# Strassen's seven products for the up and down projections of a two-layer FFN trunk on eight cores

### What is the reference?

```python
D_MODEL = 2048; D_FF = 11 * D_MODEL // 4          # 5632
for l in range(2):
    ...                                            # mixer: four branches, gates, w_o
    h, st = causal_dwconv(rmsnorm(x, norm_ffn[l]) @ ffn_up[l], past_ffn[l], ffn_dw[l])
    h_g, h_v = jnp.split(h, 2, axis=-1)
    x = x + (jax.nn.silu(h_g) * h_v) @ ffn_down[l]
y = rmsnorm(x, norm_final)
```

### What was edited?

Two output tiles and two halves of the contraction form a 2x2 block of weights (a11, a12, a21, a22), two halves of the contraction and two groups of 512 tokens a 2x2 block of inputs. Seven products of half the depth replace eight. Five of them use sums or differences of weight blocks, which are formed on the core for each pair of output tiles: three by GpSimd, two by VectorE. The sums of the inputs are formed once per layer (up, by VectorE in `scaled`, from the block input read again from DRAM and scaled by norm weight and norm factor) or once per half (down, by GpSimd in `value_sums`). ScalarE copies two products out of PSUM, VectorE combines all of them. The 81 remaining token columns, and 4 of 22 weight tiles per half of the down projection, are computed plainly. The first 6 up pairs of each layer (`NPLAIN`) also stay plain; 38 pairs per layer are in the new form. The FFN is run in two halves: 22 up pairs, 8 down pairs, 22 up pairs, 8 down pairs; the residual is stored after the first half and loaded again for the second. A down product has depth 9 (7 in the second half of the second layer). Weight buffers hold one pair each, three in rotation, and the buffer of a sum is used again for the next pair. `XS` is the scaled input, `EX` and `EP` the sums of inputs, `xd` the residual tiles, which lie over `HB` and `CV`.

```diff
+            + [("U", l, u) for u in range(22, 44)] + [("D", l, 1, p) for p in range(8)] for l in range(2)]
+    RBUF = {w: (i % 3 if l == 0 or i >= 19 else (2 - i) % 3) for l in range(2) for i, w in enumerate(MIXW[l])}
...
+    NPLAIN = 6
...
+    def weight_sum(w, i):
+
+        n = depth(w)
+        v = raw(w)
+        a11, a12, a21, a22 = v[:, 0, 0:n, :], v[:, 0, n:2 * n, :], v[:, 1, 0:n, :], v[:, 1, n:2 * n, :]
+        out = summed(w, i)
+        return {1: (out, a11, a22, ALU.add), 2: (out, a21, a22, ALU.add), 5: (out, a11, a12, ALU.add),
+                6: (out, a21, a11, ALU.subtract), 7: (out, a12, a22, ALU.subtract)}[i]
...
+    def before(w):
+
+        q = QIDX[w]
+        return FFNW[w[1]][q - 1] if q > NPLAIN else FFNW[0][59] if w[1] else None
...
+            def halves(w, lo, hi, ex, n_all, tail):
+
+                n = depth(w)
+                v = raw(w)
...
+                ps = pslot("34", w, bank=0)
+                product(ps[:, 0:512], lambda k: v[:, 0, k, :], lambda k: lo(k)[:, 512:1024], True, "m3")
+                product(ps[:, 512:1024], lambda k: v[:, 1, n + k, :], lambda k: hi(k)[:, 0:512], True, "m4")
+                a = qslot("a", w, bank=2)
+                e.wait_ge(s.pool_done, at["sw1", w])
+                product(a, lambda k: summed(w, 1)[:, k, :], lambda k: ex(0, k), True, "m1")
+                f = qslot("f", w, bank=0)
+                e.wait_ge(s.pool_done, at["sw7", w])
+                product(f, lambda k: summed(w, 7)[:, k, :], lambda k: ex(2, k), alone, "m7")
+                g = qslot("g", w, bank=1)
+                e.wait_ge(s.pool_done, at["sw6", w])
+                product(g, lambda k: summed(w, 6)[:, k, :], lambda k: ex(1, k), alone, "m6")
+                if alone:
+                    at["fg", w] = P.n
+                else:
...
+                    plain(f, 0, lambda k: tail(k)[:, 0:512], False, "f")
...
+                    plain(ps[:, 0:512], 0, lambda k: tail(k)[:, 512:1024], True, "pl12")
+                    plain(ps[:, 512:1024], 1, lambda k: tail(k)[:, 0:512], True, "pl")
+                ps = pslot("52", w, bank=1)
+                e.wait_ge(s.dve_done, at["sw5", w])
+                product(ps[:, 0:512], lambda k: summed(w, 5)[:, k, :], lambda k: hi(k)[:, 512:1024], True, "m5")
+                e.wait_ge(s.dve_done, at["sw2", w])
+                product(ps[:, 512:1024], lambda k: summed(w, 2)[:, k, :], lambda k: lo(k)[:, 0:512], True, "m2")
+                t = qslot("h", w, bank=3)
+                for x in range(2):
+                    for k in range(n_all):
+                        i = e.matmul(t[:, 81 * x:81 * x + 81], v[:, x, k, :], tail(k)[:, 1024:T] if w[0] == "D"
+                                     else XT_[:, k, 0:81], start=k == 0, stop=k == n_all - 1)
+                P.done(i, "h", w)
...
+                    halves(("U", l, u), lambda k: XS[:, k, :], lambda k: XS[:, 8 + k, :],
+                           lambda i, k: EX[8 * i + k], 16, None)
...
+                        if u > NPLAIN:
+                            swish(u - 1)
+                        e.wait_ge(s.dve_done, at["cv", l, 2 * u - 1])
+                    e.wait_ge(s.pe_done, at["m4", w])
+                    A.done(act(out=HB_B, in_=pp("34", w).rearrange("p (x t) -> p x t", x=2), func=AF.Copy), "34", w)
+                    free_p("34", w)
+                    history(2 * u)
...
+                    e.wait_ge(s.dve_done, at["d2", w])
+                    own()
+                    last_tap(2 * u)
+                    last_tap(2 * u + 1)
...
+            def taps_f(g, k):
...
                 own()
-                w = O_FDW + 264 * l + 3 * (u + 44 * part)
-                stt(cv[:, 0:1137], hb[:, 1:1138], prm(w + 1), cv[:, 0:1137], MUL, ADD)
+                cv = CV[g % 2]
+                w = O_FDW + 264 * l + 3 * (g // 2 + 44 * (g % 2))
+                stt(cv[:, 0:1137], HB[g % 2][:, k:1137 + k], prm(w + k), cv[:, 0:1137], MUL, ADD,
+                    *(() if k else ("cv", l, g)))
+
...
+            def weights(w):
+                e.wait_ge(s.u_landed[SLOT[w]], at["w", w])
+                for i in (5, 2):
+                    if before(w):
+                        e.wait_ge(s.pe_done, at["m%d" % i, before(w)])
+                    out, in0, in1, op = weight_sum(w, i)
+                    tt(out, in0, in1, op, "sw%d" % i, w)
+
...
+                    g = prm(O_NF + 16 * l + m)
+                    stt(XS[:, m, :], XL[b_][:, 0:1024], g, r(0, 1024), MUL, MUL)
+                    stt(XT_[:, m, 0:81], XL[b_][:, 1024:T], g, r(1024, T), MUL, MUL)
+                own()
+                lo, hi = XS[:, k, :], XS[:, 8 + k, :]
+                tt(EX[k], lo[:, 0:512], hi[:, 512:1024], ADD)
+                tt(EX[8 + k], lo[:, 0:512], lo[:, 512:1024], ADD)
+                tt(EX[16 + k], hi[:, 0:512], hi[:, 512:1024], ADD)
+                own()
...
+            def up_pair(u):
+                w = ("U", l, u)
+                if u == 22:
...
+                weights(w)
+                if u > NPLAIN and u != 22:
+                    conv(u - 1)
+                    value(u - 1)
+                e.wait_ge(s.act_done, at["34", w])
...
+                    e.wait_ge(s.act_done, at["stg", l, 2 * u - 1])
+                own()
+                tt(S0U, HB_B[:, 0, :], HB_B[:, 1, :], ADD)
+                e.wait_ge(s.pe_done, at["m1", w])
+                own()
+                tt(S0U, pq("a", w), S0U, ADD)
+                free_q("a", w)
+                e.wait_ge(s.pe_done, at["fg", w])
+                own()
+                tt(HB_A, FG, S0U.unsqueeze(1).broadcast_to([128, 2, 512]), ADD)
+                free_q("f", w)
+                free_q("g", w)
+                e.wait_ge(s.pe_done, at["m2", w])
+                tt(HB_B, pp("52", w).rearrange("p (x t) -> p x t", x=2), HB_B, ADD)
+                free_p("52", w)
+                own()
+                tt(HB_A, HB_A, HB_B, SUB, "d2", w)
...
+            def down_pair(h, p):
+                w = ("D", l, h, p)
+                m = 2 * p
+                weights(w)
...
+                xb = xd_two(h, m, 512, T - 512, 512)
+                last = l and h
+                for i in range(2):
+                    e.wait_ge(s.xd_landed[(m + i) % 4], at["xd", l, h, m + i])
+                e.wait_ge(s.act_done, at["34", w])
+                tt(x01, x01, S3D, ADD)
+                tt(x10, x10, s4d, ADD)
+                tt(x00, x00, s4d, ADD)
+                tt(x11, x11, S3D, ADD, "s34", w)
+                e.wait_ge(s.pe_done, at["m1", w])
+                own()
+                tt(xa, pq("a", w).unsqueeze(1).broadcast_to([128, 2, 512]), xa, ADD)
+                free_q("a", w)
+                e.wait_ge(s.pe_done, at["fg", w])
+                own()
+                tt(xa, FG, xa, ADD)
+                free_q("f", w)
+                free_q("g", w)
+                if not last:
+                    e.wait_ge(s.pe_done, at["pl", w])
+                    tt(xb, pp("pl", w).rearrange("p (x t) -> p x t", x=2), xb, ADD)
+                    free_p("pl", w)
+                e.wait_ge(s.pe_done, at["m2", w])
+                own()
+                both = pp("52", w).rearrange("p (x t) -> p x t", x=2)
+                if last:
+                    tt(XF[:, m, :], x00, both[:, 0, :], SUB)
+                    tt(x11, x11, both[:, 1, :], SUB)
+                    tt(x01, both[:, 0, :], x01, ADD)
+                    tt(XF[:, m + 1, :], both[:, 1, :], x10, ADD)
+                else:
+                    tt(xa, xa, both, SUB)
+                    tt(xb, both, xb, ADD)
+                free_p("52", w)
+                e.wait_ge(s.pe_done, at["h", w])
+                for i in range(2):
+                    v = xd(h, m + i)[:, 1024:T]
+                    tt(v, pq("h", w)[:, 81 * i:81 * i + 81], v, ADD, "x2", l, h, m + i)
+                free_q("h", w)
+                if l == 0 and h == 1:
+                    for i in (m - 1, m) if p else ():
+                        e.wait_ge(s.act_done, at["sq", "m1", i])
...
+            e.wait_ge(s.u_landed[SLOT[w]], at["w", w])
+            for i in (1, 7, 6):
+                if before(w):
+                    e.wait_ge(s.pe_done, at["m%d" % i, before(w)])
+                out, in0, in1, op = weight_sum(w, i)
+                G.done(e.tensor_tensor(out=out, in0=in0, in1=in1, op=op), "sw%d" % i, w)
+
+        def value_sums(l, u):
+
+            h, j = divmod(u, 22)
+            n = depth(("D", l, h, 0))
+            if not n <= j < 2 * n:
+                return
...
+                used(("D", l, 0, 7))
+            for to, x, y in ((EP[i], lo[:, 0:512], hi[:, 512:1024]), (EP[9 + i], lo[:, 0:512], lo[:, 512:1024]),
+                             (EP[18 + i], hi[:, 0:512], hi[:, 512:1024])):
+                G.done(e.tensor_tensor(out=to, in0=x, in1=y, op=ALU.add))
...
+            G.done(e.tensor_tensor(out=hi[:, 0:512], in0=hi[:, 0:512], in1=lo[:, 0:512], op=ALU.subtract),
+                   "acs", l, h, i)
+
```

(236 more changed lines are left out.)

403 lines of the change are left out of this document (243 added, 160 removed).

### What did one profiled run look like?

The page is one execution under the profiler, slowest core; times in us unless marked ns, Lnnn a source line. Parts: engine busy times, 40 slices in busy tenths (PEclk is TensorE's granted clock), DMA queues, the critical chain, the costliest instruction groups (busy, mean ns, idle before and its releaser), DMA issues.

```text
span 4103.7 us, 62994 instructions; the slowest of 8 cores (4094.3 to 4103.7 us)
## 1 busy us (share of the span) xinstructions
PE 3989.1 (97%) x25236; PEld 1974.9 (48%) x25236; DVE 2223.0 (54%) x2954; ACT 882.2 (21%) x1554; POOL 91.2 (2%) x174
## 2 busy tenths in 40 slices
PE   6999999999999999999999899999999999999996
PEld 3444444444444444444444444444444444444443
DVE  3999644443566666611179984444436666663004
ACT  3201311112322322211121121111133322221002
POOL 0000000000000000000000000000000000000000
PEclk8999999999999999999999999999999999999998
DMA  9334544547644443355553434443594443434567
GB/s 220 72 57 75 85 63 67 78 72 155 139 77 77 70 85 66 66 133 125 126 122 68 72 62 83 78 66 64 101 206 77 70 85 66 82 62 98 125 128 139
DMA packets 75648, 385.97 MB, mean 94 GB/s; under 512 B 8288, under 2 KB 28000, under 8 KB 58336
## 3 DMA queue, kind: packets, MB, share of 16 engines
q0 software_dynamic: 24480, 272.90, 40.9%
q1 hardware_dynamic: 32864, 70.41, 6.5%
q10 hardware_dynamic: 18016, 38.62, 3.1%
HBM read 607.13 MB, written 47.67 MB: 160 GB/s over the span
## 4 chain that ended last, share of the span: by engine, by line
PE 80%; DMA 7%; DVE 6%; issue 4%; SPq 1%; ACT 1%; DVEq 0%; ACTq 0%
PE PS L273 36%; PE PS L264 36%; PE PS L274 6%; DVE AR L867 3%; DVE AR L870 3%; DMA x_d<-AR 2%; DMA AR<-x 2%; DMA AR<-sa 2%; PE PS L518 1%; SPq L1321 1%; PE PS L370 1%; DMA AR<-x_d 0%; SPq L1318 0%; PE PS L505 0%; DVE AR L998 0%
## 5 line engine op out<-in xcount | busy, mean ns | idle before, releaser
L273 PE MATMUL PS<-AR 128*128 128x512 bf16 x8080 | 2131.8, 381 | 34.3 <-DVE AR L867 33.1
L264 PE MATMUL PS<-AR 128*128 128x512 bf16 x8080 | 1850.0, 380 | 28.4 <-DVE AR L889 23.8
L867 DVE TENSOR_TENSOR AR<-PS,AR 128x512 f32<-128x512 f32 (+5 forms) x1384 | 850.0, 634 | 1434.6 <-PE PS L274 866.4
L274 PE MATMUL PS<-AR 128*128 128x81 bf16 (+2 forms) x8080 | 1613.9, 200 | 0.0
L273 PEld LDWEIGHTS PS<-AR 128*128 128x128 bf16 x8080 | 786.0, 97 | 1007.7 <-issue 54.4
L264 PEld LDWEIGHTS PS<-AR 128*128 128x128 bf16 x8080 | 758.7, 98 | 925.6 <-issue 43.6
L870 DVE SCALAR_TENSOR_TENSOR AR<-AR 128x1137 f32<-128x1137 f32 (+7 forms) x954 | 929.6, 1013 | 325.1 <-ACT AR L797 283.2
L274 PEld LDWEIGHTS PS<-AR 128*128 128x128 bf16 x8080 | 795.1, 98 | 65.4 <-issue 1.9
L867 DVE TENSOR_TENSOR AR<-AR 128x1105 f32<-128x1105 f32 (+11 forms) x508 | 432.3, 876 | 59.2 <-ACT AR L821 14.7
L722 ACT ACTIVATE AR<-AR 128x512 f32<-128x512 f32 (+1 forms) x256 | 169.2, 664 | 956.4 <-DVE AR L867 955.5
L788 ACT ACTIVATE AR<-AR 128x1137 f32<-128x1137 f32 x176 | 218.9, 1244 | 631.8 <-DVE AR L867 631.3
(11 more groups left out here) (97 smaller groups left out, 490.7 us busy)
## 6 DMA issues: line engine op xcount, KB each, us to landing
AR<-wb POOLq DMA_DIRECT2D x99, 2048.0 KB, 17.6
x_d<-AR ACTq DMA_DIRECT2D x48, 552.5 KB, 13.0
AR<-x_d SPq DMA_DIRECT2D x48, 552.5 KB, 3.9
AR<-wd POOLq DMA_DIRECT2D x16, 1408.0 KB, 13.6
AR<-wd POOLq DMA_DIRECT2D x16, 1152.0 KB, 11.8
AR<-wr POOLq DMA_DIRECT2D x32, 512.0 KB, 6.9
AR<-x SPq DMA_DIRECT2D x16, 552.5 KB, 14.3
AR<-x SPq DMA_DIRECT2D x8, 640.0 KB, 17.1
```

The source lines that it names most:

```text
L264: i = e.matmul(ps[:, 0:512], lhs(k), rhs(k, o, o + 512), start=k == 0, stop=k == nk - 1)
L273: i = e.matmul(ps[:, 0:512], lhs(k), rhs(k, o + 512, o + 1024), start=k == 0, stop=k == nk - 1)
L274: i = e.matmul(ps[:, 512:593 - o], lhs(k), rhs(k, o + 1024, T), start=k == 0, stop=k == nk - 1)
L867: return D.done(e.tensor_tensor(out=out, in0=in0, in1=in1, op=op), *name)
```

### What were the times without the change?

| | |
|---|---|
| time, median of 3 runs | 4099.14 us (4090.94 to 4164.28) |
| span of the profiled execution | 4103.7 us (cores 4094.3 to 4103.7) |
| PE busy | 3989.1 us (97%), 25236 matmuls |
| VectorE (DVE) busy | 2223.0 us (54%) |
| ScalarE (ACT) busy | 882.2 us (21%) |
| GpSimd (POOL) busy | 91.2 us (2%) |
| mean granted clock of TensorE | 0.989 |

### What did the forecast say?

The prediction took VectorE to bound the up projection, TensorE the down projection. Gains of 15 and 58 us against losses of about 35, 20 and 35 us balanced to about zero: 4110 us, range 3970 to 4320.

### What happened to the run time?

Run time went up by 12.9%.

With the change the kernel takes 4688.82 us (median of 4 runs, 4621.26 to 5009.25) against 4097.07 us. The ratio to before is 1.129, 95% interval 1.127 to 1.131.

The account below looks back on a forecast made before the run.

Parts of the forecast that it names:

- What bounds the stage: Up projection: VectorE, not TensorE, sets the pace, with 13.6 to 14.7 us of work per pair; 14.6 us expected.
- GpSimd's sums arriving late or slowing VectorE: Cost of GpSimd's sums to the kernel, put at 35 us.
- strongest way to slower: Up pairs: GpSimd's three sums shut out VectorE's two-operand work; 14.6 us become 18.3, kernel 4360 us; slower overall had chance 0.35.
- likeliest case: Whole kernel: about the same time as before, balance about zero, 4110 us predicted; chance 0.38.
- The four other terms of the prediction: Up projection 15 us gained, down projection 58 us saved; half changes about 35 us and input preparation 20 us lost.
- The down projection: Down projection: VectorE has slack, so the saving of 272 matmuls at 212 ns is kept, 58 us.
- the passages between the halves: Two half changes per layer: HB waits for a store of 13.0 us and loads of 3.9 us; about 35 us lost.
- Preparing the inputs: Preparing the inputs beside the plain tiles costs 20 us.
- The up projection without the standstill: Up projection: 14.6 us per pair, 15 us gained over 76 pairs.
- 13.2 us per pair if it sets the pace: TensorE in an up pair: 56 products at 212 ns and 32 short ones at 40 ns, against 14.8 us before.

### Why was the prediction wrong?

The prediction was 4110 us, between 3970 and 4320; the changed kernel takes 4621.26. The main cause of the 13%: GpSimd's additions read SBUF, and while they run VectorE's instructions with two SBUF operands stand still. VectorE was the tightest engine of the new up projection, and three weight sums stop it for 6 us in a pair. With GpSimd's weight sums and in-place differences cut to 16 columns and its other input sums turned into constant fills, and everything else in place, the kernel took 4138.46 us instead of 4621.26: that one thing cost 483 us of the 524 us by which the changed kernel is over the original (4097.07). With constant fills in place of all of GpSimd's sums, so that it was busy but read nothing, the kernel took 4143.4 us.

- *What bounds the stage.* The prediction said that TensorE would stop being the limit in the up projection and VectorE take over, with 13.6 to 14.7 us of work per pair, 14.6 in all. Right: without the standstill a pair takes 14.4 us, and 13.5 when VectorE's convolution taps are cut to 64 columns as well; with the standstill VectorE is busy 95.02 of 100 us, TensorE 73.53.
- *GpSimd's part: the failed step.* The prediction set 35 us, without a working, for "GpSimd's sums arriving late or slowing VectorE" and made the standstill only its strongest way to slower. Measured, 483 us. It had no row for an addition on GpSimd, and took VectorE's pace of 1.25 us as the lower bound for one even in the slow case (18.3 us per pair, 4360 us). An addition of 1024 bf16 columns takes GpSimd 2.1 us, and the input sums of the down projection come on top; pairs with them take 22.0 us, those without 19.4.
- *Which rule bore on it.* The Trainium skill, page "SBUF — State Buffer", section "Who interferes with whom", says that a VectorE instruction with two SBUF inputs contends with a GpSimd instruction that reads SBUF, and not with one that only writes. Both halves agree with the runs here: taps of up to 7.38 us under additions, 1.40 us under fills. The prediction named this rule, kept it out of its likeliest case, and priced it too low; the operands of the taps (both in SBUF) and of GpSimd's sums (both in SBUF) were enough to put it at the centre.
- *How the standstill reached the end of the kernel.* A VectorE that is 6 us late has not read the buffer `HB` yet, ScalarE copies the next two products into it late, and TensorE finds its PSUM bank taken and waits up to 7.2 us per pair. TensorE's clock then fell too (granted 0.80 in a stretch where it idled, 1.00 before). That is a consequence and costs little: in the pair that was followed TensorE still waited 7.17 us for VectorE's late work, though its 56 long matmuls took 2 us more than at the full clock (13.99 us against 12.03).
- *What is left without the standstill.* With all sums made by VectorE, and nothing left out, the kernel took 4354.49 us: 267 less than with GpSimd's help, and still 6% over the original. The four other terms of the prediction gave -18 us together (with GpSimd's 35, +17). Measured on the kernel with GpSimd's sums cut they are +6, as the next three points say, but single terms missed by up to 47 us and offset each other, so that agreement is in part luck.
- *The down projection.* Said: 58 us saved, and 35 us lost in the passages between the halves. Per pair the saving was there, with GpSimd's sums cut: 18.7 us instead of 20.6 for a pair at half depth, 11.6 instead of 13.1 for the eight shortest, 59 us in all. But the projection as a whole took only 12.7 us less than before: one pair of each half, mostly the first, takes 26 to 28 us, because VectorE waits for the residual to be loaded again and TensorE for VectorE. These four pairs cost 42 us and one more pair 4. The 35 us were near this; the prediction did not say how a store of 13.0 us and loads of 3.9 us make them.
- *Preparing the inputs.* Said: 20 us. It took 67 with GpSimd's sums cut and 76 in the changed kernel: the six plain pairs of a layer go from 96.4 and 92.6 us to 134.7 and 130.7, since VectorE scales and adds the inputs between their taps and TensorE waits for it.
- *The up projection without the standstill.* Said: 15 us gained; measured 48 (570.3 to 546.3 us per layer). With GpSimd's sums cut the FFN stages then stand at 6 us over the original, and the kernel at 1% over it. The spans differ by 33 us (4136.9 against 4103.7), 27 of them outside these stages. Of these, 17 lie ahead of the first one; they are no work of the change, as the cores of that execution reach this stage anywhere from 1061.8 to 1085.5 us and those of the changed kernel from 1059.1 to 1066.3. The other 10 were not followed up.
- *TensorE.* Said: 13.2 us per pair if it sets the pace. With the taps cut to 64 columns too it stepped at 13.1 and 13.5 us in turn, busy 99.41 of 100 us, and the four cores of one die needed 3994.4 to 4003.1 us (the other four, at a lower granted clock, 4222.4 to 4242.9). There is no whole-kernel time on eight cores behind this. So the products brought their saving, and VectorE had no room for it.
- *What is not shown.* Whether the additions could be placed under VectorE's instructions that read PSUM, where they would stop nothing, was not tried.

### What carries over to other kernels?

Work that GpSimd takes over is not beside VectorE's work but in its place, as soon as GpSimd reads SBUF and VectorE's instruction has two SBUF operands; price it as added to VectorE's chain, at GpSimd's duration. Here VectorE does the same bf16 addition in 0.69 us that GpSimd does in 2.1, so moving all sums back to it took 267 us off. And before cutting TensorE's work by any clever product, add up the elementwise work per unit on the engine beside it: TensorE's pair went from 15.0 to a possible 13.5 us (passages between the halves included), while VectorE's work for it went from 9.7 us (64.44 of 100 us busy before) to 13.2 even without standstills (91.32 of 100 us busy at 14.4 us a pair).

### What did the runs show of the hardware?

- The standstill lasts through GpSimd instructions that follow one another: a tap that started 0.11 us after the first of three additions lasted 7.37 us, its own 1.40 and nearly the whole 6.28 of the three. VectorE did not get in between them.
- It works both ways. GpSimd's addition of 16 columns, 207 ns at the shortest, took up to 1387 ns where VectorE's taps ran, about the length of one tap. With the taps cut to 64 columns its median fell from 730 to 218 ns. The line is from the run in which the taps are whole:

```profile
L1601 POOL TENSOR_TENSOR AR<-AR x45: 207/730/1387, 1219.5 to 1420.0; 128x16 bf16<-128x16 bf16 x45
```

- A VectorE addition with one operand in PSUM is not touched: 1.21 to 1.23 us for 1024 columns in all 264 of the changed kernel, 115 us of which lay under GpSimd's additions. All additions with one operand in PSUM took as long in the changed kernel (first line) as with GpSimd's sums cut to 16 columns (second line):

```profile
L1048 DVE TENSOR_TENSOR AR<-PS,AR 128x512 f32<-128x512 f32 (+7 forms) x1284 | 958.9, 769 | 832.6 <-PE PS L348 502.7
...
L1048 DVE TENSOR_TENSOR AR<-PS,AR 128x512 f32<-128x512 f32 (+7 forms) x1284 | 960.7, 768 | 899.8 <-PE PS L348 518.2
```

- VectorE adds 1024 bf16 columns from SBUF in 0.69 us and 512 in 0.42; as many float32 ones take 1.23 and 0.69 us. So a further 512 columns cost 0.26 us in bf16 and 0.53 in float32. The prediction had left 0.7 to 1.25 us open for a weight sum. The Trainium skill, page "Advanced Engine Details and Errata", section "VectorE Performance Modes", names a mode of 2 elements per cycle for 16-bit types; the trace agrees for bf16 additions (0.26 us against 0.53).
- 32 matmuls of 81 columns, each with its own weights, took 1.35 us, 42 ns each: short matmuls in a row cost TensorE hardly more than the 40 ns that the prediction had estimated.
